# SwiGLU's gate and up products in seven block products of Strassen's form

**Profiler page.** One profiled execution on the slowest core, in us unless ns is written; L12 is line 12 of the kernel. 1 busy time (PEld: TensorE's weight loads), 2 busy tenths in 40 slices (PEclk: granted clock), 3 DMA queues, 4 the chain that ended last, 5 costly groups with the idle time before them and its releaser, 6 DMA issues.

```text
span 2683.3 us, 33390 instructions
## 1 busy us (share of the span) xinstructions
PE 2581.9 (96%) x13892; PEld 2058.5 (77%) x13892; DVE 1433.2 (53%) x1888; ACT 957.1 (36%) x1594; POOL 542.5 (20%) x565
## 2 busy tenths in 40 slices
PE   8999998999999999888999999999999989999998
PEld 7777876788888667676888888888878646888886
DVE  8875996544333488856434334433354575533432
ACT  3235544422222543623322223222233455323221
POOL 5811001322210002201222102221002133222200
PEclk9999999999999998999999999999999999999999
DMA  4433112232333222012332332233324310232232
GB/s 158 91 106 113 63 48 71 71 102 94 95 95 109 67 84 82 30 38 75 103 101 95 94 103 94 94 99 100 94 79 126 120 48 1 95 102 95 93 102 81
DMA packets 77439, 235.43 MB, mean 88 GB/s; under 512 B 15068, under 2 KB 16348, under 8 KB 76648
## 3 DMA queue, kind: packets, MB, share of 16 engines
q1 hardware_dynamic: 64176, 212.46, 24.5%
q0 software_dynamic: 4752, 11.82, 1.8%
q10 hardware_dynamic: 8360, 9.02, 1.0%
HBM read 223.28 MB, written 5.79 MB: 85 GB/s over the span
## 4 chain that ended last, share of the span: by engine, by line
PE 76%; DVE 11%; ACT 5%; POOL 4%; issue 2%; DMA 1%; ACTq 0%; DVEq 0%; POOLq 0%
PE ps L361 76%; POOL mem L378 3%; DVE mem L378 3%; DVE part L448 2%; ACT part L436 1%; DVE mem L391 1%; PE ps L372 1%; POOL mem L401 1%; DMA mem<-in_nsa_w 0%; DVE mem L3086 0%; ACT mem L524 0%; POOL mem L3341 0%; DVE part L378 0%; DVE mem L411 0%; DVE mem L396 0%
## 5 line engine op out<-in xcount | busy, mean ns | idle before, releaser
L361 PE MATMUL ps<-part,part 128*128 128x512 f32 (+2 forms) x9774 | 2243.0, 391 | 32.3 <-DVE part L448 8.6
L361 PEld LDWEIGHTS ps<-part,part 128*128 128x128 f32 (+1 forms) x9774 | 1830.1, 188 | 440.3 <-issue 16.7
L448 DVE TENSOR_TENSOR part<-mem,part 128x1024 fp32r<-128x1024 f32 (+2 forms) x419 | 563.8, 1352 | 586.1 <-ACT part L436 585.8
L436 ACT ACTIVATE part<-mem 128x1024 fp32r<-128x1024 f32 (+2 forms) x419 | 415.8, 1003 | 255.7 <-DMA mem<-in_ffa_down 57.3
L378 DVE TENSOR_TENSOR mem<-ps,mem 128x512 f32<-128x512 f32 (+1 forms) x266 | 176.7, 664 | 291.7 <-PE ps L361 282.3
L361 PE MATMUL ps<-mem 64*64 64x64 f32 (+14 forms) x3336 | 213.3, 272 | 33.0 <-ACT mem L2426 7.0
L532 POOL TENSOR_TENSOR mem<-mem 128x512 f32<-128x512 f32 x62 | 80.6, 1300 | 712.9 <-ACT mem L524 711.9
L361 PEld LDWEIGHTS ps<-mem 64*64 64x64 f32 (+6 forms) x3336 | 140.4, 146 | 92.1 <-issue 34.5
L1684 POOL TENSOR_TENSOR mem<-mem 128x512 f32<-128x512 f32 x88 | 113.8, 1293 | 382.2 <-ACT mem L1672 382.2
L1686 POOL TENSOR_TENSOR part<-mem,part 128x512 fp32r<-128x512 f32 x88 | 113.8, 1294 | 353.7 <-ACT part L1675 353.7
L1675 ACT ACTIVATE part<-mem 128x512 fp32r<-128x512 f32 x88 | 55.6, 632 | 328.6 <-DVE mem L378 328.6
(11 more groups left out here) (193 smaller groups left out, 1117.5 us busy)
## 6 DMA issues: line engine op xcount, KB each, us to landing
mem<-in_ffa_gate SPq DMA_DIRECT2D x44, 512.0 KB, 3.3
mem<-in_ffa_up SPq DMA_DIRECT2D x44, 512.0 KB, 3.3
mem<-in_ffb_gate SPq DMA_DIRECT2D x44, 512.0 KB, 3.3
mem<-in_ffb_up SPq DMA_DIRECT2D x44, 512.0 KB, 3.2
mem<-in_ffa_down SPq DMA_DIRECT2D x32, 512.0 KB, 3.5
mem<-in_ffb_down SPq DMA_DIRECT2D x32, 512.0 KB, 3.5
mem<-in_w_odd SPq DMA_DIRECT2D x24, 512.0 KB, 3.3
mem<-in_w_ab SPq DMA_DIRECT2D x22, 512.0 KB, 3.2
```

What stands on the lines that cost most here:

```text
L361: return e.matmul(out, l, r, start=start, stop=stop, skip_group_check=True)
L436: w.e.activation(K.wts[c % NH].h[:, 0:n], K.raws[c % NR][:, 0:n], ACT.Copy).then_inc(*K_A.up(("w", c)))
L448: w.e.tensor_tensor(t.l, K.raws[c % NR][:, 0:n], t.hf, SUB).then_inc(*K.V.up(("w", c)))
```

**Starting point.**

- time, median of 3 (lowest to highest): 2691.28 us (2690.15 to 2696.35)
- the profiled execution, span: 2683.3 us
- TensorE matmul busy: 2581.9 us, 96%
- TensorE weight load busy: 2058.5 us, 77%
- VectorE busy: 1433.2 us, 53%
- ScalarE busy: 957.1 us, 36%
- GpSimd busy: 542.5 us, 20%
- mean granted TensorE clock: 0.983 of full speed
- DMA: 235.43 MB, mean 88 GB/s

**Computes.**

```python
x = x + 0.5 * swiglu(rmsnorm(x, ffa_norm[layer]), ffa_gate[layer], ffa_up[layer], ffa_down[layer])
...
x = x + 0.5 * swiglu(rmsnorm(x, ffb_norm[layer]), ffb_gate[layer], ffb_up[layer], ffb_down[layer])
# swiglu(h, gate, up, down) = (silu(h @ gate) * (h @ up)) @ down
```

**Change tried.** For two hidden rows at once (a "duo", 11 in a stage) the weights are taken as a 2x2 block matrix, a11 and a12 the gate, a21 and a22 the up weights for features 0 to 511 and 512 to 1023, and the tokens likewise: b11 and b12 are features 0 to 511 of tokens 0 to 255 and 256 to 511, b21 and b22 the other features. The four results come from seven block products, in Winograd's form of Strassen's algorithm, rather than eight:

```diff
--- before.py
+++ after.py
...
     def swiglu(s, n, i):
+        first[s] = len(chunks)
+        gate, up = io[n + "_gate"][i], io[n + "_up"][i]
+        home = {"a11": 3, "a21": 2, "a22": 0, "a12": 1, "next": 4}
+        for g in range(DUOS):
+            c = len(chunks)
+            home = {"a11": home["next"], "a21": home["a21"], "a22": home["a11"], "a12": home["a12"],
+                    "next": home["a22"]}
+            for name, src, half in (("a11", gate, 0), ("a21", up, 0), ("a22", up, 1), ("a12", gate, 1)):
+                loads.append(Load(K.blocks[home[name]].rearrange("p (f n) -> p f n", f=2),
+                                  src[2 * g:2 * g + 2, :, 512 * half:512 * half + 512].rearrange("f p n -> p f n"),
+                                  home[name], (name, s, g), emptied.get(home[name])))
+            a11, a12, a22 = (K.blocks[home[name]] for name in ("a11", "a12", "a22"))
+            chunks.append(Chunk(SLOT, a11, f"raw{home['a11']}", ("a11", s, g)))
+            chunks.append(Chunk(SLOT, K.sums, "G", ("s1", s, g)))
+            chunks.append(Chunk(SLOT, K.sums, "G", ("s2", s, g)))
+            chunks.append(Chunk(SLOT, a12, f"raw{home['a12']}", ("a12", s, g)))
+            chunks.append(Chunk(SLOT, a11, "G", ("s3", s, g)))
+            chunks.append(Chunk(SLOT, a12, "G", ("s4", s, g)))
+            chunks.append(Chunk(SLOT, a22, f"raw{home['a22']}", ("a22", s, g)))
+            K.homes[s, g] = {name: (K.blocks[home[name]], f"raw{home[name]}") for name in ("a11", "a12", "a21", "a22")}
+            emptied[home["a21"]] = ("G", ("s3", s, g))
+            emptied[home["a11"]] = ("V", ("w", c + 4))
+            emptied[home["a12"]] = ("V", ("w", c + 5))
+            emptied[home["a22"]] = ("V", ("w", c + 6))
         for o in range(8):
+            for part in down_parts(o):
+                rows(n + "_down", [o], P * len(part), at=P * part[0], i=i)
+    def late_blocks(event):
+        for buffer in (2, 3, 4):
+            emptied[buffer] = ("V", event)
+    late_blocks(("even_y2", 7))
...
+def weight_sums_gpsimd(K, w, s, g, *which):
+    home, c = K.homes[s, g], K.first[s] + 7 * g
+    (a11, a11_count), (a12, a12_count), (a21, a21_count), (a22, a22_count) = (
+        home[n] for n in ("a11", "a12", "a21", "a22"))
+    for n in which:
+        if n == 1:
+            w.wait_ge(*K.counts[a21_count]["a21", s, g])
+            w.wait_ge(*K.counts[a22_count]["a22", s, g])
+            if g:
+                w.wait_ge(*K.V["w", c - 5])
+            tt(w, K.sums, a21, a22, ADD, ("s1", s, g))
+        elif n == 2:
+            w.wait_ge(*K.counts[a11_count]["a11", s, g])
+            w.wait_ge(*K.V["w", c + 1])
+            tt(w, K.sums, K.sums, a11, SUB, ("s2", s, g))
+        elif n == 3:
+            w.wait_ge(*K.V["w", c])
+            tt(w, a11, a11, a21, SUB, ("s3", s, g))
+        else:
+            w.wait_ge(*K.V["w", c + 3])
+            tt(w, a12, a12, K.sums, SUB, ("s4", s, g))
...
+def second_half_vector(K, w, s, j, gain, freed=()):
+    H, k = K.hidden, 4 + j
+    for event in freed:
+        w.wait_ge(*K.P[event])
+    sums, g = H.mixed_sum[j], gain(k)
+    w.wait_ge(*K.A["scaled", s, j])
+    w.wait_ge(*K.V[("x", s - 1 if s != 3 else 1), k])
+    w.e.scalar_tensor_tensor(out=sums[:, 0:HT], in0=K.x[:, k, HT:T], scalar=g, in1=H.scaled[:, HT:T], op0=MUL,
+                             op1=SUB).then_inc(*K.V.up(("t3", s, j)))
+    w.wait_ge(*K.V["t3", s, j])
+    w.e.tensor_tensor(sums[:, HT:2 * HT], sums[:, 0:HT], H.scaled[:, 0:HT], ADD).then_inc(*K.V.up(("t2", s, j)))
+    w.wait_ge(*K.V["t2", s, j])
+    w.e.scalar_tensor_tensor(out=sums[:, 2 * HT:3 * HT], in0=K.x[:, k, 0:HT], scalar=g, in1=sums[:, HT:2 * HT],
+                             op0=MUL, op1=SUB).then_inc(*K.V.up(("sums", s, j)))
+    w.wait_ge(*K.A["b2", s, j])
+    w.e.scalar_tensor_tensor(out=H.b2[j].l, in0=K.x[:, k, :], scalar=g, in1=H.b2[j].hf, op0=MUL,
+                             op1=SUB).then_inc(*K.V.up(("b2", s, j)))
+    w.wait_ge(*K.A["mixed", s, j])
+    w.e.tensor_tensor(H.mixed[j].l, sums, H.mixed[j].hf, SUB).then_inc(*K.V.up(("mixed", s, j)))
...
+    def operand(self, i, j):
+        if i < 2:
+            return ("b11", "t1")[i], (self.b11, self.t1)[i][j]
+        if i in (3, 5):
+            return "b2", self.b2[j].cols(HT * (i == 5), HT)
+        return "mixed", self.mixed[j].cols(HT * {4: 0, 2: 1, 6: 2}[i], HT)
...
+def product_tensor(K, w, s, g, i, acc, opens):
+    c, ap = next_weights(K, w)
+    for j in range(4):
+        name, x = K.hidden.operand(i, j)
+        w.wait_ge(*K.V[name, s, j])
+        for f in range(2):
+            done = mm3(w.e, acc[:, HT * f:HT * f + HT], ap.cols((4 * f + j) * P, P), x,
+                       opens and j == 0 and f == 0, j == 3)
+    done.then_inc(*K.P.up(("w", c), ("product", s, g, i)))
...
 def swiglu_tensor(K, w, s):
 
     K.ring(0, 1, 2, 3, 4, 5, 6, 7)
+    for g in range(DUOS):
+        X = K.take(w, ("X", s, g), K.V)
+        product_tensor(K, w, s, g, 0, X, True)
+        Z = K.take(w, ("Z", s, g), K.V)
+        product_tensor(K, w, s, g, 1, Z, True)
+        if g == 0:
             norm_tensor(K, w, s, K.ss)
             if s == 3:
                 norm_tensor(K, w, 2, K.odd.sum)
+        Y = K.take(w, ("Y", s, g), K.V)
+        product_tensor(K, w, s, g, 2, Y, True)
+        w.wait_ge(*K.A["p1", s, g])
+        product_tensor(K, w, s, g, 3, X, False)
+        w.wait_ge(*K.V["p6", s, g])
+        product_tensor(K, w, s, g, 4, Y, False)
+        w.wait_ge(*K.V["p5", s, g])
+        product_tensor(K, w, s, g, 5, Z, False)
+        w.wait_ge(*K.V["c22", s, g])
+        product_tensor(K, w, s, g, 6, Y, False)
+    for o in range(8):
+        acc = K.take(w, (("x", s), o), K.V)
+        parts = down_parts(o)
+        for n, part in enumerate(parts):
+            c, ap = next_weights(K, w)
+            for i, f in enumerate(part):
+                count = K.V if low_on_vector(f) else K.G
+                w.wait_ge(*count["hid", s, f])
+                done = mm3(w.e, acc, ap.cols(P * i, P), K.hidden.hid[f], n == 0 and i == 0,
+                           n == 2 and i == len(part) - 1)
+            done.then_inc(*K.P.up(("w", c), *([(("x", s), o)] if n == 2 else [])))
...
+def low_on_vector(f):
+    return f >= 7 and f % 2 == 1
...
+def combined_vector(K, w, s, g, i):
+    H, e = K.hidden, w.e
+    p1, p5, p6 = H.p1[g % 2], H.p5[g % 2], H.p6
+    if i:
+        w.wait_ge(*K.P["product", s, g, i])
+    if i == 1:
+        w.wait_ge(*K.A["p1", s, g])
+        if g > 1:
+            w.wait_ge(*K.G["up2", s, g - 2])
+        e.tensor_tensor(p5, K.acc("Z", s, g), p1, ADD).then_inc(*K.V.up(("p5", s, g)))
+    elif i == 2:
+        w.wait_ge(*K.A["p1", s, g])
+        if g:
+            w.wait_ge(*K.V["gate2", s, g - 1])
+        e.tensor_tensor(p6, K.acc("Y", s, g), p1, ADD).then_inc(*K.V.up(("p6", s, g)))
+    elif i == 3:
+        e.tensor_tensor(H.duo[g][:, :, 0:HT], halves_of(K.acc("X", s, g)), b(K.rstd[:, 0:HT], [P, 2, HT], 1),
+                        MUL).then_inc(*K.V.up(("X", s, g), ("gate1", s, g)))
+    elif i == 4:
+        w.wait_ge(*K.V["p5", s, g])
+        e.tensor_tensor(p5, K.acc("Y", s, g), p5, ADD).then_inc(*K.V.up(("c22", s, g)))
+    elif i == 5:
+        w.wait_ge(*K.V["p6", s, g])
+        e.tensor_tensor(p6, K.acc("Z", s, g), p6, ADD).then_inc(*K.V.up(("Z", s, g)))
+        w.wait_ge(*K.V["Z", s, g])
+        e.tensor_tensor(H.duo[g][:, :, HT:T], halves_of(p6), b(K.rstd[:, HT:T], [P, 2, HT], 1), MUL).then_inc(
+            *K.V.up(("gate2", s, g)))
+    elif i == 6:
+        e.tensor_tensor(p1, K.acc("Y", s, g), p1, ADD).then_inc(*K.V.up(("Y", s, g), ("c21", s, g)))
...
 def swiglu_vector(K, w, s, nxt, gain):
     c = K.first[s]
+    weights_lo(K, w, c + 5)
+    squares_vector(K, w, s, 0)
+    for g in range(DUOS):
+        for i in range(7):
+            if g == 0 and i == 2:
+                squares_vector(K, w, s, 1)
+            if g == 0 and i == 3:
+                w.wait_ge(*K.A["rstd", ("ms", s)])
+            if g == 1 and i == 1:
+                squares_vector(K, w, s, 2)
+            weights_lo(K, w, c + 7 * g + i + 4)
+            if s == 3 and 2 <= g <= 9 and i == 0:
+                w.wait_ge(*K.A["rstd", ("ms", 2)])
+                stt(w, K.x[:, g - 2, :], K.x[:, g - 2, :], K.pc("final_norm", g - 2), K.hidden.rstd1, MUL, MUL)
+            combined_vector(K, w, s, g, i)
+    w.wait_ge(*K.V["gate2", s, DUOS - 1])
+    w.e.tensor_scalar(K.rstd, K.rstd, 0.5, None, MUL).then_inc(*K.V.up(("half", s)))
+    for f in range(7, FF):
+        if low_on_vector(f):
+            low_vector(K, w, s, f)
+    w.wait_ge(*K.V["half", s])
+    for o in range(9):
+        if o < 8:
+            weights_lo(K, w, c + 77 + 3 * o + 5)
+            if s == 5 and o == 7:
+                second_half_vector(K, w, 6, 1, gain, down_freed(K, 1))
+                second_half_vector(K, w, 6, 2, gain, down_freed(K, 2))
+                weights_lo(K, w, K.first[6] + 3)
```

(205 more changed lines are left out.)

170 lines of the change are left out of this document (95 added, 75 removed).

**Forecast.** TensorE's stream sets the time, but a loop through the weight sums cancels its 57 us gain to near 0; starts and tails add 32 less 7 us: 2691 + 25 = 2716 us, range 2655 to 2765.

**Effect.** New time over old: 1.084, so slower.

The changed kernel takes 2918.26 us (2913.75 to 2925.66), the kernel before beside it 2693.82 us (2690.15 to 2697.01): the ratio is 1.084, with a 95% interval of 1.0819 to 1.0862. It is 224 us slower.

A forecast was written before the change was run, and what follows sets the result against it.

The forecast's parts named there:

- A matmul of 256 columns at 122 ns, 1.3 us gained for each group: TensorE's gate and up products: 168 matmuls of 256 columns take 20.5 us against 21.8, 57 us over 44 groups if nothing else binds.
- The weight sums close a loop: From product 4's end to the same point a group later, through weight sums, second silu and products: 20.5 or 21.8 us plus handovers.
- The loop takes 21.0 us in early groups and 22.3 in late ones: Each stage: four groups at 21.0 us, seven with a hidden row's low part at 22.3, both including 0.5 us of handovers.
- No word of the clock: Product 4 in the loop was put at 3.0 us; the forecast has no term for a lower TensorE clock.
- The ring hides behind the stream at the margin: Gate and up groups: loop of 21.0 or 22.3 us against 21.8 before, so gain near 0 in the four stages together.
- Starts and tails 25 us: Four SwiGLU stages: 6 us at each start, 2 us of tail before down, 32 us in all, less 7 for existing waits.

**Why the prediction was wrong.**

It forecast 2716 us (2655 to 2765), 25 us slower; the kernel was 224 us slower, outside the range, though on the side forecast. The mechanism was named beforehand, a loop of dependences as long as TensorE's stream; its length was wrong.

The main cause: a ring of dependences (product 4, the parts of sum 1, sum 2, the second silu, the two products of silu and up with sum 3 between them, sum 4, its parts, the sum of results for the next product 4) runs through TensorE, ScalarE, VectorE and GpSimd. It takes 24.2 us for each of the early groups of two hidden rows and 27.2 us for each late one, in which GpSimd also makes the low part of a hidden row, while TensorE's seven products need 20.2 us and the kernel before took 21.8. With the four weight sums left out the kernel took 2660.3 us; with them made at full load but used by nobody, 2739.9; with them in the path of the weights, 2918.3. So 178 us are the ring, with the slower clock that its waits bring, and at most 80 us the load.

1. *A matmul of 256 columns at 122 ns, 1.3 us gained for each group.* Right, and slightly cautious. Without the sums 1169 of them took 140.4 us, 120 ns each, 20.2 us a group. The gain was 1.6 us a group and is in the 2660.3 us. The Trainium skill, in "TensorE: Matmul & The Clock Gate", section "LDWEIGHTS (loading the stationary operand)", gives about 107 ns for 128 columns by its formula, the same as it takes to stream 256 columns at 2.4 GHz. The trace agrees that the loads lie beside the matmuls (140.2 us of loads in the same 140 us); whether a load or the stream sets the 120 ns it cannot tell, since both would take equally long.

2. *The weight sums close a loop, and which operations lie in it.* Right: the chain of waits of the changed kernel, followed once round, names the same operations in the same order.

3. *The loop takes 21.0 us in early groups and 22.3 in late ones.* This step failed; the terms were mis-sized. (As listed they add up to 0.15 us more than the forecast wrote, which decides nothing.) One late turn measured 28.0 us (27.2 in the mean). Against the forecast: product 4 itself 5.36 for 3.0, the low part of sum 4 2.45 for 1.4, the low part of the hidden row 2.17 for 1.3, the two products on GpSimd 1.82 and 1.57 for 1.3 each, sum 3 3.28 for 2.6. These six come to 5.75 us more, the whole difference to 22.3. Of it 2.4 us are product 4, which ran mostly at the lower clock (step 4), and 3.4 us the other five, in which GpSimd and VectorE meet. I took each duration from a kernel in which the two seldom worked at once. In the changed kernel's trace GpSimd's sum takes 2.38 us beside an idle VectorE and up to 3.4 beside a busy one, and the low part takes 1.22 us alone and up to 3.5 beside a GpSimd operation. VectorE's sums with one operand in PSUM kept their 0.68 to 0.69 us. It is a wait and not a slower pace: each of the five began while such an operation of the other engine was still running, and lasted for the rest of that operation and then about its own time. The Trainium skill, in "SBUF — State Buffer", section "Who interferes with whom", states that a VectorE instruction with two inputs in SBUF contends with a GpSimd instruction that reads SBUF, and that one with at most one SBUF input does not, outside its 2-port modes; the trace agrees, with the durations above. No run took this wait away and left the ring as it was, so its share of the loss is read from the trace alone.

4. *No word of the clock.* The forecast priced product 4 at full clock. In the four SwiGLU stages up to the first down result the granted clock falls from 2.4 to 1.2 GHz 46 times, for 244 us in all (7 us in the kernel before), in or behind the waits before product 4, and the distance of two matmuls goes from 120 to 213 ns there. Because product 4 is in the ring, slow matmuls lengthen the next turn. Filling the waits with useless matmuls held the clock at 0.99 in place of 0.90 and took 31 us off the whole and 50 us off these stages, so the clock is a part, not the main one: late groups still took 25.6 us. The Trainium skill describes the two levels and that idling brings the lower one ("TensorE: Matmul & The Clock Gate", "What's actually happening"); the trace agrees.

5. *The ring hides behind the stream at the margin, so the gain and the loss cancel.* The ring was forecast 0.8 us under and 0.5 us over the pace of before, so this failed with step 3; measured 2.4 and 5.4 us over it, the 40 periods inside the stages (ten from group to group in each of four) lose 16 x 2.4 + 24 x 5.4, which is 168 us. That the order in the ring counts, and not the work alone, was shown twice, with all work kept: the same low parts of hidden rows made elsewhere in GpSimd's queue gave 2852.6 us and late groups of 24.3 us; one sum moved ahead in VectorE's queue gave 2839.7 us and late groups of 24.1 us. Neither leaves the ring under 21.8 us.

6. *Starts and tails 25 us.* 14 us too little. The four SwiGLU stages up to the first down result took 1233.9 us; less the 40 periods, 1039.4 us in all, they leave 194.5 us; the kernel before, less 40 periods at 21.8, leaves 155: 39 us more. With the sums left out it was 23 us more (982.4 less 804.6, against 155).

Left open: 28 us more outside the SwiGLU stages, of which 18 in the first two layers. There the kernels of this study with nearly the same code took 517 to 526 us, the kernel before 506, with the low clock granted for 43 us and 20 us in the two traces; what sets this off was not tried. With the sums left out these parts still took 20 us more than before, which is why that kernel gained only 34 us in all.

**What to carry to other kernels.**

When a change takes work from the bottleneck engine and makes its operands depend on others, follow the dependences once round a period and compare the ring with the stream; at a margin of a few per cent, assume that it loses. Take the durations in the ring as they are with both GpSimd and VectorE at work on SBUF operands, not as they were when one was idle: 1.2 to 2 times as long in the turn followed here, because whichever began second waited for the other. Price TensorE's own piece of the ring at the lower clock if it stands behind a wait in each turn: 5.36 us for 2.9 here. In queues that run in order, look at what stands ahead of the awaited operation; moving one of them was worth 66 and 79 us here.

**What the runs showed of the hardware.**

- fp32r matmuls of 128x128 by 256 columns follow each other at 120 ns at full clock (13.4 ns over 256 columns at 2.4 GHz), and those of 512 columns at 227 ns before (13.5 ns over): the same fixed part. The rows of 256 and 280 columns in the kernel before, 130 and 134 ns, held gaps: from start to start half of them took at most 114 and 129 ns.
- GpSimd's 128x1024 float32 sum and VectorE's low part of the same size wait for each other when both have their operands in SBUF. In the changed kernel's trace from 520 us on, 125 low parts began while a GpSimd operation ran; they took the rest of that operation and 1.08 us more, all of them within 0.01 us, against 1.22 us for one alone. The 79 sums of GpSimd that began under a low part took its rest and some 2.26 us more, against 2.38. So a duration is set by how much of the other's operation is left: 2.38 to 3.4 us for the sum, 1.22 to 3.5 for the low part. Here VectorE's begins 0.87 us after GpSimd's and ends 1.09 us behind its end (the chain of waits counts 2.45 of its 2.65 us):

```profile
694.09 2.43 POOL L444 TENSOR_TENSOR mem<-cst 128x1024 f32<-128x1024 f32 x1 [0.26 <-DMA cst<-in_ffa_up]
...
694.96 2.65 DVE L513 TENSOR_TENSOR part<-mem,part 128x1024 fp32r<-128x1024 f32 x1 [4.19 <-ACT part L502]
```

- A VectorE operation with a scalar operand and two 128x512 inputs took 2.8 us under such a sum, against 0.75 before.
- Waits before product 4 came once a group, 3.9 us in the mean (173.3 us in 44), and the clock fell in nearly every group: the mean granted clock of the four stretches was 0.89 to 0.91, against 0.99 to 1.00 before.
